# Moving the split inputs from 192 to 64 bytes past the weights, modulo 256

**Trace summary.** The page is one execution under the profiler, slowest core; times in us unless marked ns, Lnnn a source line. Parts: engine busy times, 40 slices in busy tenths (PEclk is TensorE's granted clock), DMA queues, the critical chain, the costliest instruction groups (busy, mean ns, idle before and its releaser), DMA issues.

```text
span 3398.5 us, 80043 instructions
## 1 busy us (share of the span) xinstructions
PE 3363.6 (99%) x29184; PEld 3321.8 (98%) x29184; DVE 2498.1 (74%) x4441; ACT 1962.4 (58%) x3485; POOL 736.2 (22%) x709
## 2 busy tenths in 40 slices
PE   8999999999999999999999998999999999999999
PEld 7999999999999999999999998999999999999999
DVE  7886688788875555677788878999667776666555
ACT  5466655677755555555545556665565665555554
POOL 1001130377777733555100000000000000000000
PEclk9999999999999999999999999999999999999999
DMA  8967788577787766877988863556455555556565
GB/s 327 337 229 242 254 308 293 162 190 187 187 193 194 192 204 223 268 244 246 340 329 322 332 226 126 174 164 187 162 188 191 187 190 193 191 191 195 189 192 179
DMA packets 234085, 758.61 MB, mean 223 GB/s; under 512 B 60072, under 2 KB 63664, under 8 KB 221104
## 3 DMA queue, kind: packets, MB, share of 16 engines
q1 hardware_dynamic: 167328, 608.57, 53.5%
q0 software_dynamic: 62624, 139.63, 15.1%
q10 hardware_dynamic: 3952, 7.91, 0.6%
HBM read 732.78 MB, written 21.11 MB: 222 GB/s over the span
## 4 chain that ended last, share of the span: by engine, by line
PE 92%; DVE 5%; issue 1%; ACT 1%; DMA 1%; DVEq 0%; SPq 0%; ACTq 0%
PE PS L505 23%; PE PS L511 23%; PE PS L510 22%; PE PS L654 7%; PE PS L664 7%; PE PS L662 7%; DVE wlo L1713 1%; DMA raw<-peer_v_dram 1%; DVE big L1707 0%; PE PS L939 0%; PE PS L764 0%; DVE big L1634 0%; DVE wlo L1563 0%; DVE wlo L1915 0%; PE PS L928 0%
## 5 line engine op out<-in xcount | busy, mean ns | idle before, releaser
L1065 ACT ACTIVATE whi<-raw 128x512 fp32r<-128x512 f32 x1864 | 1156.2, 630 | 1027.8 <-PE PS L511 677.9
L1563 DVE TENSOR_TENSOR wlo<-raw,whi 128x512 fp32r<-128x512 f32 x1480 | 1018.2, 702 | 611.1 <-ACT whi L1065 607.5
L505 PE MATMUL PS<-tok_parts_hi,whi 128*128 128x256 f32 x2048 | 569.7, 278 | 0.9 <-ACT big L1292 0.7
L511 PE MATMUL PS<-tok_parts_hi,wlo 128*128 128x256 f32 x2048 | 568.1, 277 | 0.0
L654 PE MATMUL PS<-whi,ev_parts_hi 128*128 128x256 f32 x2032 | 564.4, 278 | 0.9 <-DVE wlo L1563 0.9
L664 PE MATMUL PS<-whi,ev_parts_lo 128*128 128x256 f32 x2032 | 564.5, 278 | 0.0
L662 PE MATMUL PS<-wlo,ev_parts_hi 128*128 128x256 f32 x2026 | 562.4, 278 | 0.0
L510 PE MATMUL PS<-tok_parts_lo,whi 128*128 128x256 f32 x2030 | 561.5, 277 | 0.0
L1713 DVE TENSOR_TENSOR wlo<-raw,whi 128x512 fp32r<-128x512 f32 x564 | 381.2, 695 | 126.5 <-ACT whi L1156 81.4
L437 POOL DMA_INDIRECT gates_dram<-big x256 | 423.6, 1654 | 207.9 <-issue 94.7
L1156 ACT ACTIVATE whi<-raw 128x512 fp32r<-128x512 f32 x436 | 271.1, 629 | 245.7 <-PE PS L511 238.5
(11 more groups left out here) (555 smaller groups left out, 8212.8 us busy)
## 6 DMA issues: line engine op xcount, KB each, us to landing
raw<-peer_u_dram SPq DMA_DIRECT2D x256, 512.0 KB
raw<-peer_v_dram SPq DMA_DIRECT2D x256, 512.0 KB
raw<-w_in_dram SPq DMA_DIRECT2D x240, 512.0 KB
big<-w_mod_dram POOLq DMA_DIRECT2D x96, 1024.0 KB, 6.4
raw<-w_up_dram SPq DMA_DIRECT2D x176, 512.0 KB
raw<-w_down_dram SPq DMA_DIRECT2D x88, 512.0 KB
raw<-w_out_dram SPq DMA_DIRECT2D x64, 512.0 KB
gates_dram<-late POOLq DMA_DIRECT2D x16, 1024.0 KB, 8.0
```

What stands on the lines that cost most here:

```text
L505: pe.matmul(out, hi, rhi, start=start, stop=False, **more)
L511: return pe.matmul(out, lo, rhi, start=False, stop=stop, **more)
L1065: f(whi[:, m % PAIRS, quarter(q)], raw[:, m % RING, quarter(q)], ACT.Copy).then_inc(hi_ready, 1)
L1563: dv.tensor_tensor(wlo[:, m % PAIRS, quarter(q)], raw[:, m % RING, quarter(q)], whi[:, m % PAIRS, quarter(q)], ALU.subtract).then_inc(lo_r ...
```

**Old kernel.**

| what | value |
|---|---|
| time, median of 3 (lowest to highest) | 3,391.45 us (3,390.85 to 3,393.6) |
| span of the profiled execution | 3,398.5 us |
| mean granted TensorE clock | 0.997 of full speed |
| busy: PE, PEld, VectorE, ScalarE | 99%, 98%, 74%, 58% |
| chain that ended last, by engine | PE 92%, VectorE 5% |
| matmuls in all | 29,184 |
| of these with peer_u's input (`tok_parts`), peer_v's (`ev_parts`), `up_parts` | about 6,140, 6,140 and 3,456 |
| with `early` (258 columns) | 768 |
| with `hhi`, `hlo` (272 and 256 columns) | 1,536 and 1,152 |

**Task.**

```python
# first block
proj = rms_norm(h, norm_mix) @ w_in                 # then two kinds of attention
h = h + merged @ w_out
q = rms_norm(h, norm_ffn) @ peer_w_query            # product keys pick 16 experts per head of 16,384
a = gelu(einsum('thkd,td->thk', peer_u[idx], hb))
h = h + einsum('thk,thkd->td', g * a, peer_v[idx])
# second block
proj = (rms_norm_2(x, norm1_g) * (1 + sc1) + sh1) @ w_in_2   # attention, and a state-space branch with w_glu
merged = sigmoid(gate_a) * (y_attn @ w_attn_br) + sigmoid(gate_s) * (y_ssm @ w_ssm_br)
x = x + g1 * (merged @ w_out_2)
up = causal_dwconv((rms_norm_2(x, norm2_g) * (1 + sc2) + sh2) @ w_up, conv_w, conv_b)
x = x + g2 * ((silu(gt) * val) @ w_down)
```

**Patch.** The split inputs with rows of 256 columns move by 128 bytes, modulo 256. With the weights stationary, the input lay 192 bytes beyond the weights and now lies 64 beyond. In peer_v, where the split input is the stationary operand, it lay 64 bytes beyond the weights and now lies 192 beyond, so that there too the moving operand lies 64 bytes beyond the stationary one in place of 192. The early up tiles move from 80 to 64. The first projection's input and the first step of peer_v (`ev_first`) stay. No instruction is added or taken away.

```diff
--- before.py
+++ after.py
@@ -122,15 +122,15 @@
             return [split_view(name + part, at + k * KC * KEYS * 4 + beyond, rows, row, SEQ)
                     for k, part in enumerate(("_hi", "_lo"))]
 
-        sb_hi, sb_lo = parts("sb_parts", 8, 192)
-        tok_hi, tok_lo = parts("tok_parts", KC, 192)
-        in_hi_, in_lo_ = parts("in_parts", KC, 192)
-        ya_hi, ya_lo = parts("ya_parts", 8, 192)
-        at_hi, at_lo = parts("at_parts", 8, 8 * SEQ * 4 + 192)
-        mg_hi, mg_lo = parts("mg_parts", 8, 8 * SEQ * 4 + 192)
-        up_hi, up_lo = parts("up_parts", KC, 192)
-        dn_hi, dn_lo = parts("dn_parts", 2, 192)
-        ev_hi, ev_lo = parts("ev_parts", 2, 64)
+        sb_hi, sb_lo = parts("sb_parts", 8, 64)
+        tok_hi, tok_lo = parts("tok_parts", KC, 64)
+        in_hi_, in_lo_ = parts("in_parts", KC, 64)
+        ya_hi, ya_lo = parts("ya_parts", 8, 64)
+        at_hi, at_lo = parts("at_parts", 8, 8 * SEQ * 4 + 64)
+        mg_hi, mg_lo = parts("mg_parts", 8, 8 * SEQ * 4 + 64)
+        up_hi, up_lo = parts("up_parts", KC, 64)
+        dn_hi, dn_lo = parts("dn_parts", 2, 64)
+        ev_hi, ev_lo = parts("ev_parts", 2, 192)
         raw = sb("raw", [P, RING, HALF])
         whi = sb("whi", [P, PAIRS, HALF], F32R)
         wlo = sb("wlo", [P, PAIRS, HALF], F32R)
@@ -211,10 +211,10 @@
         modacc = region(19968, MOD_EARLY, D)
         modring = region(24320, MOD_RING, D)
         modring_mid, modmid = region(16 * KEYS, 2, D), region(12592, D)
-        ask_hi = split_view("ask_hi", at_big + 4 * 8496, KC, SEQ, SEQ)
-        ask_lo = split_view("ask_lo", at_big + 4 * 14640, KC, SEQ, SEQ)
-        fox_hi = split_view("fox_hi", at_big + 4 * 24304, 8, SEQ, SEQ)
-        fox_lo = split_view("fox_lo", at_big + 4 * 26352, 8, SEQ, SEQ)
+        ask_hi = split_view("ask_hi", at_big + 4 * 8464, KC, SEQ, SEQ)
+        ask_lo = split_view("ask_lo", at_big + 4 * 14672, KC, SEQ, SEQ)
+        fox_hi = split_view("fox_hi", at_big + 4 * 24272, 8, SEQ, SEQ)
+        fox_lo = split_view("fox_lo", at_big + 4 * 26320, 8, SEQ, SEQ)
         hm = region(0, KC, SEQ)
 
         up_base = small_t[:, 0:2, :].rearrange("p a b -> p (a b)")
@@ -254,17 +254,17 @@
         a2_vn = [region(B2 + 1024 + 2560 * k, 2, SEQ) for k in range(2)]
         a2_p = [region(B2 + 1536 + 2560 * k, 2, 2, SEQ) for k in range(2)]
         a2_pt = [region(B2 + 2560 + 2560 * k, 2, 2, SEQ) for k in range(2)]
-        ysh = split_view("ysh", at_big + 4 * (B2 + 6192), 8, SEQ, SEQ)
-        ysl = split_view("ysl", at_big + 4 * (B2 + 8240), 8, SEQ, SEQ)
+        ysh = split_view("ysh", at_big + 4 * (B2 + 6160), 8, SEQ, SEQ)
+        ysl = split_view("ysl", at_big + 4 * (B2 + 8208), 8, SEQ, SEQ)
         glug = region(B2, 8, SEQ)
-        mhi = split_view("mhi", at_big + 4 * (8 * SEQ - 16), 8, SEQ, SEQ)
-        mlo = split_view("mlo", at_big + 4 * (16 * SEQ - 16), 8, SEQ, SEQ)
+        mhi = split_view("mhi", at_big + 4 * (8 * SEQ - 48), 8, SEQ, SEQ)
+        mlo = split_view("mlo", at_big + 4 * (16 * SEQ - 48), 8, SEQ, SEQ)
         mtmp = region(B2 + 2048, 2, SEQ)
         h2b = region(B2 + 2560, KC, SEQ)
         sqb = region(B2 + 6656, KC, SEQ)
         acc_t = region(0, 2, D)
         act = region(0, FC, SEQ)
-        early = split_view("early", at_big + 4 * (24 * SEQ + 20), 2 * KC, 320, 320).rearrange("p (h c) w -> p h c w", h=2)
+        early = split_view("early", at_big + 4 * (24 * SEQ + 16), 2 * KC, 320, 320).rearrange("p (h c) w -> p h c w", h=2)
         cva = region(B2, SEQ)
         cgt = region(B2 + 256, SEQ)
         keysx = region((TAIL - 8) * SEQ, D)
```

**Forecast.** TensorE was taken to bound the kernel. About 24,000 touched matmuls, with 64 and 192 bytes costing the same, plus likeliest half of 4.5 us back from the early tiles, gave 3,389 us, range 3,335 to 3,480.

**Effect.** The edit cost 2.0% of the run time.

The changed kernel takes 3,460.15 us (median of 4 runs, 3,445.48 to 3,470.66) against 3,391.15 us (3,387.93 to 3,393.6): a ratio of 1.0201, 95% interval 1.0167 to 1.0234. It is 2% slower, and its four runs now spread over 25 us where those of before spread over 6 (and 13 over all 24 runs of before on record). The profiled execution of after spans 3,448.4 us, near the lower end of its runs; that of before, 3,398.5 us, is a little longer than any of its four timed here. So the two traces differ by 49.9 us, less than the 69 us between the medians.

What follows compares the result with a forecast made beforehand.

Steps and rivals of the forecast that it cites:

- TensorE sets the time: Whole kernel: the chain of waits is 92% PE, and touched matmuls follow each other without a gap.
- the sum is the number of touched matmuls times the change of one: About 24,000 touched matmuls times the change of the 6.6 ns each pays beyond its columns, plus the early up tiles.
- I take from this that 64 and 192 cost the same: From the first projection: 12.5 ns beyond the columns at 0, 64, 128 and 192 bytes, so the move costs nothing.
- at every distance alike: First projection: 126 ns per matmul of 272 columns, whether its chunk lies 0, 64, 128 or 192 bytes from the weights.
- The way to the other side: Touched matmuls: 64 bytes spoils weight-load clearance, 24,000 x 5.9 ns = 142 us, giving 3,533 us; slower overall 0.33.
- The early tiles of the up projection: Early up tiles, at 80 bytes: 768 x 5.9 ns = 4.5 us come back if whole steps of 64 cure them; half likeliest.

**Why the prediction was wrong.**

The time, 3,460 us, lay inside the range of 3,335 to 3,480 only because the range was wide; the forecast, no change with 3,389 as the likeliest, was wrong. The main cause of the measured 2%: a stream of these matmuls, back to back, runs at one of two paces, 113.3 or 117.8 ns for 256 columns, and can keep its pace for thousands of matmuls. In the profiled executions 27% of the matmuls whose input moved run at the fast pace with the inputs at 64 bytes, where at 192 it was 83%. Two things do that, in roughly equal parts. At 192 bytes a slow stream was fast again behind the cut of one matmul into 240 and 16 columns in 17 of 21 cases; at 64 bytes it rarely was (6 of 43). Taking the cuts out cost 1.1% at 192 bytes and nothing clear at 64. And without any cut the kernel at 64 bytes is still about 1.0% slower than the one at 192 (1.0211 and 1.0108 of the time before), since uncut streams at 64 are slow nearly throughout (2% fast in the profiled execution, against 55%).

Point by point:

- That TensorE sets the time and the sum is the number of touched matmuls times the change of one: right. PE's share of the chain rose to 96%, and stage by stage the added 50 us between the profiled executions are later starts of the same matmuls. They did not quite follow each other without a gap: peer_u had 13.4 us in distances of 200 ns and more, which fell to 4.9 and hid part of the cost.
- "I take from this that 64 and 192 cost the same": this is the step that failed. It rested on the first projection, whose chunks lie at 0, 64, 128 and 192 bytes in turn and seem to start evenly, 0.37 to 0.38 us for three matmuls. Averaged over that projection's 272-column matmuls in the trace of before, they do not: 126.8, 124.9, 127.3 and 125.3 ns for one, so "at every distance alike" was a reading of rounded rows. The chunks at 64 and 192 do lie within 0.4 ns of each other there, with 64 the quicker, while streams that keep to one distance differ the other way and by 4.45 ns: the mixed stream was no test of them. With the input of the up projection alone at 64 bytes, that stage's 3,456 matmuls took 407.0 us in place of 391.7, and the kernel 0.4% more.
- The way to the other side was named, slower because 64 bytes spoils what 192 gives, but its price was too high: 5.9 ns on each of 24,000 matmuls, 142 us. The slow pace costs 4.45 ns, and between the two traces 56 of 100 of these matmuls went over to it: an estimate of 24,000 x 0.56 x 4.45 = 60 us, from which shorter waits take some. The reason given there, weight loads that no longer keep clear of the moving reads, was not tested.
- The early tiles of the up projection, moved from 80 to 64 bytes, were to give back up to 4.5 us at a whole step of 64 bytes. They went from 120.0 to 119.1 ns, and with them alone moved the kernel took 3,393.05 us, a ratio of 0.9998.
- The cuts were seen in the code and not read. The windows of the kernel before on either side of the cut in the down projection, 469 and 487 matmuls in 55 us, were there to be had ahead of the change: they show both paces at one and the same distance.

What sets a stream's pace inside the chip is not settled. The placing of the cut's second piece alone is not it: at 64 bytes a cut at column 208, which puts that piece where it lay before but makes it longer, restored none of 52 slow streams, and one at column 128 restored 7 of 44. The place of the moving operand by itself is an unlikely rival: in peer_v, where the weights move and stayed where they were, the uncut kernel was fast in 80% of the matmuls in the old layout and in none in the new one. But no run moved both operands together at an unchanged distance, and other distances than 64 and 192 were not tried for these streams.

**What to carry to other kernels.**

Where TensorE is 99% busy, busy time hides a change of pace: count the matmuls in a window, or take the distance of their starts, stage by stage, and look for two values of it. A trick that works in one layout (here the cut matmul, 17 of 21 streams at 192 bytes) may not work in another (6 of 43 at 64): when the layout moves, measure the trick again. A stretch that mixes two conditions is no test of either. And one traced execution is one draw: where the pace of a stage can differ from run to run, set its trace against the times of the other runs.

**What the runs showed of the hardware.**

At a granted clock of 1.00, equal matmuls of 128 x 128 by 256 columns of float32r start 113.33 ns apart in some streams and 117.78 in others, for up to 3,396 in an unbroken row, with DMA, VectorE and ScalarE much alike. Moving one operand by 128 bytes against the other changed which of the two a stream took: the up projection ran at 113.33 with its input 192 bytes past the weights, modulo 256, and at 117.78 with it at 64. A cut matmul (17 of 21 slow streams at 192 bytes were fast behind it), the start of a stage (three matmuls in 0.36 us, then in 0.34) or a short pause (0.41 us between two starts) can switch it. The Trainium skill, "TensorE: Matmul & The Clock Gate", section "Wait — 56ns, not 53.3ns?", gives the distance of warm back-to-back matmuls as their columns at 2.4 GHz and about 2.5 ns. For 256 columns that would be 109.2 ns, an estimate from that page; both paces of these float32r streams are above it, and the measurements decide.
